# Four norm transitions of a two-block transformer kernel: the last squares summed by TensorE, the last half handled tile by tile, and the joint projection begun with the context's tokens

**Profiler page.** How to read it: one execution, slowest core, us unless ns; L and a number is a source line. 1 busy time by engine, 2 the same in 40 slices (tenths; PEclk the granted TensorE clock), 3 DMA queues, 4 the chain that set the end, 5 groups by cost and what they waited for, 6 DMA issues and landing times.

```text
span 2497.1 us, 42884 instructions
## 1 busy us (share of the span) xinstructions
PE 2416.8 (97%) x14638; PEld 2135.6 (86%) x14638; DVE 1763.0 (71%) x2848; ACT 1189.2 (48%) x1703; POOL 0.2 (0%) x4
## 2 busy tenths in 40 slices
PE   6999999899999999999899999898999999999997
PEld 6998899888888888889888977577888888888886
DVE  6666577898878888889864344456777567766775
ACT  5454444566545654445513332344665444444453
POOL 0000000000000000000000000000000000000000
PEclk9999999999999999999899999999999999999998
DMA  6775566788768886787555411134555556555553
GB/s 242 272 249 194 179 235 222 288 302 277 265 237 273 275 277 233 269 278 253 184 186 197 143 61 66 34 126 143 193 185 186 192 177 194 184 193 178 192 186 126
DMA packets 140153, 508.80 MB, mean 204 GB/s; under 512 B 15392, under 2 KB 17440, under 8 KB 139552
## 3 DMA queue, kind: packets, MB, share of 16 engines
q1 hardware_dynamic: 140064, 507.60, 58.9%
HBM read 505.44 MB, written 2.10 MB: 203 GB/s over the span
## 4 chain that ended last, share of the span: by engine, by line
PE 91%; DVE 5%; ACT 2%; issue 1%; DMA 1%; SPq 0%; DVEq 0%; ACTq 0%
PE ps L951 42%; PE ps L953 20%; PE ps L974 7%; PE ps L975 7%; PE ps L976 6%; PE ps L1270 1%; PE ps L950 1%; PE ps L1001 1%; ACT hi L513 1%; PE ps L1003 1%; PE ps L1002 1%; DVE lo L1397 1%; DMA raw<-in_stream 1%; DVE xnf L1481 1%; PE ps L1012 1%
## 5 line engine op out<-in xcount | busy, mean ns | idle before, releaser
L1397 DVE TENSOR_TENSOR lo<-raw,hi 128x1024 fp32r<-128x1024 f32 x754 | 917.0, 1222 | 527.9 <-ACT hi L513 519.1
L513 ACT ACTIVATE hi<-raw 128x1024 fp32r<-128x1024 f32 x754 | 795.8, 1059 | 835.2 <-PE ps L953 449.0
L951 PE MATMUL ps<-hs,hi 128*128 128x512 f32 x3008 | 1048.7, 395 | 4.3 <-DVE hs L1470 1.8
L953 PE MATMUL ps<-hs,lo 128*128 128x256 f32 x2820 | 797.6, 283 | 0.0
L951 PEld LDWEIGHTS ps<-hs,hi 128*128 128x128 f32 x3008 | 554.4, 189 | 121.1 <-issue 5.2
L953 PEld LDWEIGHTS ps<-hs,lo 128*128 128x128 f32 x2820 | 532.3, 189 | 8.6
L951 PE MATMUL ps<-hid,hi 128*128 128x512 f32 x1216 | 421.9, 394 | 0.0
L953 PE MATMUL ps<-hid,lo 128*128 128x256 f32 x1136 | 320.6, 282 | 0.0
L951 PEld LDWEIGHTS ps<-hid,hi 128*128 128x128 f32 x1216 | 223.2, 188 | 45.9
L974 PE MATMUL ps<-xs,hi 128*128 128x258 f32 (+2 forms) x784 | 229.6, 293 | 7.9 <-DVE lo L1397 5.7
L1420 DVE SCALAR_TENSOR_TENSOR wm<-wm,cbx 128x1024 f32<-128x1024 f32 x192 | 234.1, 1219 | 0.0
(11 more groups left out here) (282 smaller groups left out, 2853.0 us busy)
## 6 DMA issues: line engine op xcount, KB each, us to landing
raw<-in_stream SPq DMA_DIRECT2D x754, 512.0 KB, 4.2
wm<-in_mod_stream SPq DMA_DIRECT2D x192, 512.0 KB, 4.5
h<-in_tokens SPq DMA_DIRECT2D x4, 544.0 KB, 5.1
cx<-in_ctx_tokens SPq DMA_DIRECT2D x1, 2048.0 KB, 10.1
out_tokens<-h SPq DMA_DIRECT2D x4, 512.0 KB, 3.0
cbx<-in_c_rows SPq DMA_DIRECT2D x1, 1024.0 KB, 12.2
cbc<-in_c_rows SPq DMA_DIRECT2D x1, 1024.0 KB, 7.6
na<-in_na_bias SPq DMA_DIRECT2D x1, 1024.0 KB, 4.7
```

Of the source, the lines that this page charges most:

```text
L513: act.activation(hi[:, slot, :], raw[:, slot, :], ACT.Copy).then_inc(hi_done, 1)
L951: ins = pe.matmul(both, hi[:, slot, w], pair, start=kt == 0, stop=kt == last_k)
L953: ins = pe.matmul(ps[:, bank, 0:NX], lo[:, slot, w], x_hi, start=False, stop=False)
L1397: dve.tensor_tensor(lo[:, slot, :], raw[:, slot, :], hi[:, slot, :].bitcast(F32), ALU.subtract)\
```

**Old kernel.**

| | us |
|---|---|
| median of 3 runs | 2496.46 |
| the profiled execution, its own time | 2498.9 |
| its span in the trace | 2497.1 |
| TensorE busy | 2416.8 (97%) |
| VectorE busy | 1763.0 (71%) |
| ScalarE busy | 1189.2 (48%) |
| out1 to first FFN: last matmul ends, statistic's last matmul ends, first matmul of the next layer | 470.27, 474.97, 478.32 |
| dn1c to joint, the same | 1225.11, 1231.63, 1236.33 |
| out2 to second FFN, the same | 1726.64, 1732.12, 1735.68 |
| dn2c to the end: last matmul ends, statistic's last matmul ends | 2480.93, 2485.64 |
| from one joint matmul of 512 columns to the next, at 1240 us, and at 1243 us | 0.43, 0.23 |

**Reference program.**

```python
def rmsnorm(x, g):
    xf = x.astype(jnp.float32)
    y = xf * lax.rsqrt(jnp.mean(xf * xf, axis=-1, keepdims=True) + EPS)
    return (y * g.astype(jnp.float32)).astype(x.dtype)
...
    # first block
    h = h + hybrid_mixer(rmsnorm(h, norm_mix[l]), ...)            # ends in y @ w_out
    h = h + swiglu(rmsnorm(h, norm_ffn[l]), w_gate[l], w_up[l], w_down[l])
    h = rmsnorm(h, final_norm)
...
    # second block
    h = rmsnorm_2(x, g_attn[l]) * (1 + sc1) + sh1
    hc = rmsnorm_2(xc, g_attn[l]) * (1 + csc1) + csh1
    cq, ckv, kr, qn, kn, vn, f = split_columns(h @ w_in[l])
    cq_c, ckv_c, kr_c, qn_c, kn_c, vn_c, f_c = split_columns(hc @ w_in[l])
...
    x = x + gt1 * (jnp.concatenate([o_mla, o_na, o_fn], axis=-1) @ w_out[l])
    h2 = rmsnorm_2(x, g_ffn[l]) * (1 + sc2) + sh2
    x = x + gt2 * conv_ffn(h2, w_up[l], conv_w[l], conv_b[l], w_down[l])
    return rmsnorm_2(x, g_final)
```

**Modification.** For the last half of the four projections, tile 0 is added to `h` when its own last matmul is done, tile 1 at the end of the half, both straight from PSUM and with the gate where there is one; ScalarE squares each tile by itself. The last half of `out2` and `dn2c` is computed with three matmuls of 256 columns for each weight tile (hi by hi, hi by lo, lo by hi) instead of one of 512 and one of 256. VectorE's three closing additions are gone: TensorE accumulates two halves of the running sum and the two last squares with four matmuls for each of the two columns of tokens. The split of one ring chunk, the fourth of the next layer, moves from the end of the projection to behind the fourth tile of the norm. The first half of `joint` first takes the context's tokens with all four chunks, with the statistics and the spreading between its first parts, then the block's own tokens with the same four chunks. The scaling of `h` by the final norm is spread over the halves of `joint`. `dn1c`, `joint` and `out2` are written out instead of looped.

```diff
         if part == "c":
-            out.append(Layer("dn" + tag + part, 2, 4, 3, loop=tag == "1", x_at=last_at))
+            out.append(Layer("dn" + tag + part, 2, 4, 3, loop=False, x_at=last_at))
...
           + ffn_layers("1", ((1, 4), (0, 5)), (1, 5), (0, 2, 4, 6))
-          + [Layer("joint", 2, 2, 4, x_at=tuple(range(8))), Layer("kr", 1, 1, 2, tiles=1),
              Layer("vn", 1, 2, 4, tiles=4), Layer("uk", 1, 4, 1), Layer("uv", 1, 4, 1, tiles=4),
-             Layer("uq", 1, 6, 1), Layer("out2", 4, 2, 4)]
+             Layer("uq", 1, 6, 1), Layer("out2", 4, 2, 4, loop=False)]
...
+        def final_half(ly, it, hf):
+
+            return ly.name in SUMS and it == ly.its - 1 and hf == ly.halves - 1
+
+        def direct(ly, it, hf):
+
+            return ly.name in DIRECT or final_half(ly, it, hf)
...
+        def tiles_added(ly, n, plain=False):
+
+            return (bank_free, ly.tbase + 4 + n) if ly.name in DIRECT or plain else (res_done, RES[ly.name] + n)
...
                 for rows, c0, c1 in token_columns(name):
-                    ins = act.activation(tok_std(name)[0:rows, c0:c1], ps[0:rows, bank, c0:c1], ACT.Sqrt,
+                    src = ps[0:rows, 4:6, 0] if name in ("ffn1", "final1", "ffn2", "final2") else ps[0:rows, bank, c0:c1]
+                    ins = act.activation(tok_std(name)[0:rows, c0:c1], src, ACT.Sqrt,
...
                 def squares(it, hf):
                     n0 = it * ly.tpi + 2 * hf
+                    if final_half(ly, it, hf):
+                        for t in range(2):
+                            act.wait_ge(*tiles_added(ly, n0 + t + 1, True))
+                            if gain is not None:
+                                act.activation(gsqb[:, hf % 2, t, :], hx[:, n0 + t, :], ACT.Square, scale=dcol(gain, n0 + t))
+                            act.activation(sqb[:, hf % 2, t, :], hx[:, n0 + t, :], ACT.Square,
+                                           scale=KT ** -0.5).then_inc(sum_sq, 1)
+                        return
...
-                        if ly.name not in DIRECT:
+                        if not direct(ly, it, hf):
                             second_halves(ly, it, hf)
-                        prepare(ly, it, hf, max(ly.c - 1, 1))
+                        if not final_half(ly, it, hf):
+                            prepare(ly, it, hf, max(ly.c - 1, 1))
...
+
+            def last_split(ly, k):
+                if k == 3:
+                    prepare(ly, ly.its - 1, ly.halves - 1, ly.c - 1)
 
...
             act.wait_ge(gsum_step, 2)
             act.activation(tok_std("attn2")[:, 0:2], tok[:, 130:132], ACT.Sqrt, bias=col("eps")).then_inc(std_ready, 1)
-            norm_hi("attn2", lambda k: hs2[:, 0, k, 0, :], lambda k: mod[:, M_SHIFT1 + k:M_SHIFT1 + k + 1])
+            norm_hi("attn2", lambda k: hs2[:, 0, k, 0, :], lambda k: mod[:, M_SHIFT1 + k:M_SHIFT1 + k + 1],
+                    lambda k: last_split(LY["dn1c"], k))
...
@@ -968,13 +992,16 @@
                             pe.wait_ge(*x_ready(kt))
                         w = slice(k * width + t * P, k * width + t * P + P)
                         x_hi, x_lo = xs(kt)
-                        acc_ = ps[:, bank, 0:n]
+                        acc_ = ps[:, bank, col0:col0 + n]
                         if len(x_hi.shape) == 3:
                             acc_ = acc_.rearrange("p (a n) -> p a n", a=2)
                         pe.matmul(acc_, hi[:, slot, w], x_hi, start=kt == 0, stop=False)
                         pe.matmul(acc_, hi[:, slot, w], x_lo, start=False, stop=False)
                         ins = pe.matmul(acc_, lo[:, slot, w], x_hi, start=False, stop=kt == last_k)
-                ins.then_inc(chunk_used, 1)
+                    if t == 0 and j == ly.c - 1 and final_half(ly, it, hf):
+                        ins.then_inc(tile0_done, 1)
+                if used:
+                    ins.then_inc(chunk_used, 1)
...
-            def residual_stats(ly, name, last=True):
-                pe.wait_ge(sum_added, ADD0[ly] + LY[ly].its * LY[ly].halves + 4)
-                token_stats(name, [ssum[:, 0, :]], last=last)
+            def residual_stats(name, norm, gain=False):
+                halves = LY[name].its * LY[name].halves
+                kinds = [(ssum, sqb, 0)] + ([(gsum, gsqb, 2)] if gain else [])
+                pe.wait_ge(sum_added, ADD0[name] + halves + 1)
+                pe.wait_ge(std_ready, NTH[norm])
+                for i in range(4):
+                    if i >= 2:
+                        pe.wait_ge(sum_sq, SUMS[name] + halves + i - 1)
+                    for total, part, c0 in kinds:
+                        x = total[:, i, :] if i < 2 else part[:, 1, i - 2, :]
+                        for th in range(2):
+                            ins = pe.matmul(ps[:, 4 + c0 + th, 0:1], x[:, th * P:th * P + P], mean[:, 0:1],
+                                            start=i == 0, stop=i == 3)
+                ins.then_inc(stat_ready, 1)
...
                 def body(it):
                     for hf in range(ly.halves):
+                        if final_half(ly, it, hf):
+                            triple(ly, it, hf, NX, lambda kt: (xs(kt)[0][:, 0, :], xs(kt)[0][:, 1, :]))
+                            continue
                         wide(ly, it, hf, xs, x_ready if hf == 0 else None)
...
-            residual_stats("dn1c", "final1", last=False)
-            for th in range(2):
-                ins = pe.matmul(ps[:, 4, 2 + th:3 + th], gsum[:, 0, th * P:th * P + P], mean[:, 0:1], start=True, stop=True)
-            ins.then_inc(stat_ready, 1)
-            spread("final1", 5)
-            pe.wait_ge(cxn_ready, 8)
-            pe.wait_ge(gsum_step, 3)
-            spread("attn2", 6, tok[:, 132:134])
-            ly = LY["joint"]
-            pe.wait_ge(bank_free, ly.tbase + 4)
-
             def both_of(kt):
                 return hs2[:, :, kt, 0, :], hs2[:, :, kt, 1, :]
 
-            def body(it, ly=ly):
-                for hf in range(2):
-                    triple(ly, it, hf, 2 * NX, both_of, lambda kt: (xs_ready, SPLIT["attn2"] + kt + 1))
-            run(pe, ly, body)
+            def joint_part(j, a):
+                piece(LY["joint"], 0, 0, j, NX, lambda kt: (hs2[:, a, kt, 0, :], hs2[:, a, kt, 1, :]),
+                      None if a else lambda kt: (xs_ready, SPLIT["attn2"] + kt + 1), col0=a * NX, used=not a)
+
+            pe.wait_ge(cx_done, 8)
+            for j in range(4):
+                joint_part(j, 1)
+                if j == 0:
+                    residual_stats("dn1c", "final1", gain=True)
+                if j == 1:
+                    pe.wait_ge(gsum_step, 3)
+                    spread("attn2", 6, tok[:, 132:134])
+                    spread("final1", 5)
+            for j in range(4):
+                joint_part(j, 0)
+            for it, hf in ((0, 1), (1, 0), (1, 1)):
+                triple(LY["joint"], it, hf, 2 * NX, both_of)
...
                 def add_direct(it, hf, last):
-                    dve.wait_ge(chunk_used, last + 5)
+                    if final_half(ly, it, hf):
+                        dve.wait_ge(tile0_done, list(SUMS).index(ly.name) + 1)
+                    else:
+                        dve.wait_ge(chunk_used, last + 5)
                     for t in range(2):
-                        hk = h[:, bass.ds(it * ly.tpi + 2 * hf + t, 1), NM:N1].rearrange("p a n -> p (a n)")
-                        dve.tensor_tensor(hk, ps[:, (2 * hf + t) % 4, 0:NX], hk, ALU.add).then_inc(bank_free, 1)
+                        if t == 1:
+                            dve.wait_ge(chunk_used, last + 5)
+                        n = it * ly.tpi + 2 * hf + t
+                        if gate is None:
+                            dve.tensor_tensor(hx[:, n, :], ps[:, (2 * hf + t) % 4, 0:NX], hx[:, n, :], ALU.add).then_inc(bank_free, 1)
+                        else:
+                            dve.scalar_tensor_tensor(hx[:, n, :], ps[:, (2 * hf + t) % 4, 0:NX], mod[:, gate + n:gate + n + 1],
+                                                     hx[:, n, :], ALU.mult, ALU.add).then_inc(bank_free, 1)
...
                         prepare(ly, it, hf, 1, ly.c - 1)
+                        if final_half(ly, it, hf):
+                            add_direct(it, hf, last_chunk(ly, it, hf))
+                            continue
...
                 run(dve, ly, body)
-                if sums:
-
-                    pairs = [(ssum, sqb)] + ([(gsum, gsqb)] if gsums else [])
-                    for step in range(3):
-                        dve.wait_ge(sum_added, ADD0[ly.name] + halves + 1 + step)
-                        if step == 1:
-                            dve.wait_ge(sum_sq, SUMS[ly.name] + halves + 1)
-                        for total, part in pairs:
-                            ins = dve.tensor_tensor(total[:, 0, :], total[:, 0, :],
-                                                    total[:, 1, :] if step == 0 else part[:, 1, step - 1, :], ALU.add)
```

(56 more changed lines are left out.)

**Outcome.** Change in run time: -0.36%.

The changed kernel takes 2487.99 us (median of 8 runs, 2483.19 to 2488.98) against 2496.01 us (8 runs, 2493.82 to 2500.42): the ratio is 0.9964 with a 95% interval of 0.9954 to 0.9975, a gain of about 8 us. The forecast was 2480.5 us, a gain of 15.5. The time lies just inside the range at its upper end.

The account below looks back on a forecast made before the run. The prediction took TensorE (97% busy) to bound the kernel; 7.5 us from three norms plus 8 us at joint made a gain of 15.5 us, hence 2480.5 us, with 2474 to 2488 us in 8 of 10 cases.

Parts of the forecast that it names:

- the two main terms of the sum: Whole kernel: 7.5 us gained at the three norms without other work, and 8 us gained before joint.
- What bounds the kernel, and the four places: Whole kernel: TensorE, 97% busy, sets the time; gains only at the four norms, where it waits 16.6 us for VectorE.
- The three norms without other work: Before both FFNs and at the end: statistic complete after about 1.5 us; net gains 1.8, 2.5 and 3.2 us.
- The split moved into the norm: FFN norms: the ring chunk's split gives back its 1.24 us on VectorE and some 0.2 us of waiting for ScalarE.
- Joint, 8 us forecast: From dn1c to the end of joint's first half: 27.8 us instead of 35.7, 8 us gained.
- The statistic's matmuls: Norm before joint: some 2.0 us of TensorE time left over beside the context's parts.
- The wait for the fourth chunk: Joint's first half: the fourth chunk, split only behind norm tile 3, comes about 2.4 us after TensorE wants it.
- The eight parts: Joint's first half: 24 matmuls of 256 columns per part, one every 0.12 us, 2.8 us each, 22.4 us in all.
- the tenths that the forecast named: Taking joint, out2 and dn1c out of their loops may add some tenths of a us to the gain.

**Why the prediction was right in direction and twice too large in size.**

The forecast was 2480.5 us, a gain of 15.5 us; measured were 2487.99 us, a gain of 8.0. The main cause of the measured gain is the shorter closing of the squares: the statistic was complete 1.7 us after out1, out2 and dn2c, where it had taken 4.7 to 5.5. The main cause of what is missing is the transition to joint. There the new order (the context's tokens first, in the time of the norm) filled the wait but gained nothing: with both kinds of tokens together again the kernel took 2487.16 us, with the new order 2488.76 beside it. With the weight chunk that the change holds back (the fourth one of joint) split ahead of the norm it took 2483.76, and with the statistic's matmuls in two blocks besides 2480.51. That the time lay within the stated 2474 to 2488 us is owed to the width of the range: of the two main terms of the sum one was right, and of the other at most 3 of 8 us came, for another reason than the forecast gave.

**What bounds the kernel, and the four places: right.** TensorE stays 97% busy, and its 16.6 us of waits for VectorE's last additions are gone from the list of waits.

**The three norms without other work, 7.5 us forecast: right, slightly small.** They gave 2.1, 2.6 to 3.1 and 3.5 us, 8.2 to 8.7 in all, against one trace of the kernel before. The forecast had the statistic complete at 1.5 us (measured 1.68) and did not count that TensorE is then still at full clock: the spreading fell from 1.23 to 0.71 us at each, and the granted clock from out2's end to the next layer was 1.00 over 4.7 us, where it had been 0.70 over 9.1. That this gain belongs to the closing is read from the traces; no run undid it.

**The split moved into the norm gives 1.4 us back in each FFN: right.** Out2 to the next layer's first matmul became 4.3 us shorter, out2 to the end of the first split behind the norm 2.8, so 1.5 went back. That fits the forecast's reading that VectorE paces this stage. Whether moving the split pays at these two norms was not measured by itself.

**Joint, 8 us forecast: this step failed.** It gave 3.0 us in one trace and 1.4 in another. The forecast had 27.8 us from dn1c to the end of joint's first half (eight parts of a chunk with one kind of tokens, 22.4 us, and 5.4 us for the statistic, the spreading and a wait); the first trace has 33.4. Its terms, one by one:

- The statistic's matmuls, 2.0 us forecast, took 3.5. There are 16 of them, and the trace has two records for each, 0.11 us apart. The forecast sized them too short, though the kernel before has a block of 16 such matmuls at 1406.8 us, of 4.5 us. The weight loads are busy for the whole 3.30 us of the window there, although each matmul has one column. The Trainium skill, "TensorE: Matmul & The Clock Gate", section "Back-to-back issue gap", has the spacing set by weight load and matmul together; the trace agrees, with loads that fill the time.
- The clock, not in the forecast. It assumed that filling the gap keeps TensorE at 2.4 GHz. But behind the 3.5 us of one-column matmuls the granted clock fell to half, and the second context part took 4.4 us instead of 2.9 in one trace, 5.3 in the other. The trace of the kernel before had shown this too: behind its block at 1406.8 us TensorE ran at 0.50. Cut into two blocks of 1.6 to 1.7 us with a context part between, the same matmuls left the clock at 1.00, and the part took 2.9 to 3.0.
- The wait for the fourth chunk, 2.4 us forecast, was 2.7 to 2.8 by the list of waits and was right as such. But it had a second price: TensorE came back at half clock (0.51 over the next 3.3 us), 1.6 us more. The Trainium skill, same page, section "What's actually happening", ties the clock to how busy the engine has been recently, with two levels and the lower one after idling. The trace agrees here, with 2.8 us of standing ahead of the fall. Behind the statistic the clock fell although the profile's busy time is 100% there, so that number does not foretell the clock. The same section has the point of change vary between executions of one kernel; two traces of the same code here have half clock over part and over all of the second context part.
- The eight parts, 2.8 us each in the forecast. Its own 24 matmuls at 0.12 us make 2.9, and a part takes 2.9 to 3.0 at full clock (the first part of the changed kernel, and the second one of the run with the statistic in two blocks). Over eight parts this is 0.6 us, a slip of rounding.
- These five (1.5, 1.5, 0.3, 1.6 and 0.6 us) make 5.5 of the 5.6 us between 27.8 and 33.4.

With the chunk split early and the statistic in two blocks this stretch took 27.6 us and the kernel 2480.51, nearly the forecast's 27.8 and 2480.5. That is chance: the forecast's sum holds a wait of 2.4 us that this kernel does not have, and is 2.1 us short in the statistic and the parts.

**What the forecast overlooked in the order of work.** It charged the wait for the chunk to joint but did not ask what the joint transition would have gained without the new order. It would have had 2.7 us without it, at 33.7 us in place of 36.4 (one trace each). So of the 8 us credited to joint the new order was to bring over 5, and brought none. The wait itself came from putting the same rule (split behind the fourth tile) where it has no use: at joint VectorE was idle for 3.8 us right ahead of the norm, waiting for the spreading, which stood behind a context part. In the FFNs the rule keeps the split off the path to the statistic; here the path ran through TensorE.

**The rest.** Loops written out: no effect was isolated. The stretch from joint's squares to out2's end differs by 1.6 us between two traces of the same changed kernel, so the tenths that the forecast named can't be told there. Out1's end was 2.5 us later than before in the first trace and 0.9 us in a second trace of the same code, so most of the 2.5 us differs from one execution to the next.

**What to carry to other kernels.**

Filling a wait of the bound engine pays only if nothing the filler needs is produced behind the very event that was waited for: list each buffer of the filler (here the fourth chunk) and when it is ready, before the order is changed. Place helper work such as a split where its engine is idle in that transition, not by one rule for all; the move that did no visible harm at two norms cost 5 us at the third. Long runs of very narrow matmuls are not free filler: look at the granted clock of the stretch behind them, and where it falls try to cut them up between wider ones, which kept it in the one kernel that did so here.

**What the runs showed of the hardware.**

TensorE can be 100% busy in the profile and still lose its clock. After 3.5 us of matmuls of one column, with weight loads back to back, the granted clock fell to half (0.61 over 4.4 us, 0.50 over 5.3 us, 0.62 over 4.5 us in three traces with one block); after two blocks of 1.6 to 1.7 us it stayed at 1.00 (one trace). Each of the six kernels traced, the one before included, also has a block near 1400 us of 16 matmuls of one column, right behind TensorE at full clock. In five traces the clock falls during the block, which takes 4.1 to 4.8 us; in the sixth it takes 3.6 us at 1.00, and the fall comes about 1.4 us behind it. In the kernel before (bounds; length; busy time of TensorE; granted clock; DMA share; GB/s):

```profile
1400.00:1406.80 6.80, 6.80 (x40) 1.00 0.62 220
1406.80:1411.20 4.40, 4.40 (x33) 0.79 0.41 140
1411.20:1414.00 2.80, 2.80 (x14) 0.50 0.44 168
```

So it rests on nine blocks that the fall comes with or behind one long block of such matmuls, and on one kernel that cutting the block up avoids it. The same code in two executions had the half clock for different lengths, with joint's transition 1.5 us longer in the one that had more of it.
